# Feed-forward output projections in matmuls over 256 tokens instead of 512

## The edit

Every matmul of the output projections becomes two, over tokens 0 to 255 and 256 to 511, into the two halves of the same bank. Each of the two names the same 128x128 weights. Only `g2` has `token_parts = 2`; every other product stays as it was.

```diff
+    token_parts = 1
...
-                        return e.matmul(out, m.WL[:, s, c, 0:t.cols], H[:, k0 + c, :], start=False, stop=last)
+                        return self.product(e, out, m.WL[:, s, c, 0:t.cols], H[:, k0 + c, :], False, last)
...
-                        e.matmul(out, m.WH[:, s, c, 0:t.cols], H[:, k0 + c, :], start=(x == 0 and c == 0), stop=False)
-                        e.matmul(out, m.WH[:, s, c, 0:t.cols], L[:, k0 + c, :], start=False, stop=False)
+                        self.product(e, out, m.WH[:, s, c, 0:t.cols], H[:, k0 + c, :], x == 0 and c == 0, False)
+                        self.product(e, out, m.WH[:, s, c, 0:t.cols], L[:, k0 + c, :], False, False)
...
+    def product(self, e, out, weights, moving, first, last):
+        n = SEQ // self.token_parts
+        for part in range(self.token_parts):
+            tokens = slice(part * n, (part + 1) * n)
+            mm = e.matmul(out[:, tokens], weights, moving[:, tokens], start=first and part == 0, stop=last,
+                          skip_group_check=self.token_parts > 1)
+        return mm
...
             g2 = Gemm(m, DC // 2, tiles, vec_per_iter=4, rhs_ready=g1.s0, splits=2, squares=2)
+            g2.token_parts = 2
```

## The program it belongs to

```python
def swiglu(x, w_in, w_out):
    a, b = jnp.split(x @ w_in, 2, axis=-1)
    return (jax.nn.silu(a) * b) @ w_out          # w_out: 2816 x 1024

h = h + 0.5 * swiglu(rmsnorm(h, g_ff1[i]), w_ff1_in[i], w_ff1_out[i])
...
h = h + 0.5 * swiglu(rmsnorm(h, g_ff2[i]), w_ff2_in[i], w_ff2_out[i])
```

## Baseline

| | before |
|---|---|
| time, median of 2 runs | 3402.94 us (3402.30 to 3403.57) |
| span of the profiled execution, one of these runs | 3401.4 us |
| PE (matmul) busy | 3301.1 us, 97%, 16322 matmuls |
| PEld (weight load) busy | 2611.0 us, 77%, 16322 loads |
| VectorE, ScalarE, GpSimd busy | 54%, 33%, 41% |
| share of PE in the chain that ended last | 83% |
| granted TensorE clock | 9 tenths or more in 39 of 40 slices, 8 in one |

### One profiled run, no edit

One profiled execution on the slowest core, in us unless ns is written; L12 is line 12 of the kernel. 1 busy time (PEld: TensorE's weight loads), 2 busy tenths in 40 slices (PEclk: granted clock), 3 DMA queues, 4 the chain that ended last, 5 costly groups with the idle time before them and its releaser, 6 DMA issues.

```text
span 3401.4 us, 44063 instructions
## 1 busy us (share of the span) xinstructions
PE 3301.1 (97%) x16322; PEld 2611.0 (77%) x16322; DVE 1848.6 (54%) x2928; ACT 1113.3 (33%) x1836; POOL 1385.9 (41%) x691
## 2 busy tenths in 40 slices
PE   9999999999999999999999999999999999999998
PEld 7888877778888788887777888887776666777676
DVE  5532378875433464234888643335545648575753
ACT  4222234422222422223443222223234642344332
POOL 4444454444444344444544444443242223322342
PEclk9999999999999999999999999999999989999999
DMA  5333332244433334333313443344642222322221
GB/s 147 93 116 92 106 88 66 60 122 135 131 89 110 102 120 146 88 102 95 81 44 101 127 133 91 94 155 124 212 131 60 59 57 68 60 46 69 84 86 50
DMA packets 632956, 335.01 MB, mean 98 GB/s; under 512 B 97774, under 2 KB 622703, under 8 KB 631247
## 3 DMA queue, kind: packets, MB, share of 16 engines
q1 hardware_dynamic: 608062, 286.80, 30.4%
q10 hardware_dynamic: 23680, 44.32, 3.6%
q0 software_dynamic: 1040, 1.57, 0.1%
HBM read 308.65 MB, written 23.98 MB: 98 GB/s over the span
## 4 chain that ended last, share of the span: by engine, by line
PE 83%; DVE 11%; issue 3%; ACT 2%; POOL 0%; DVEq 0%; DMA 0%; ACTq 0%; POOLq 0%
PE ps L345 25%; PE ps L334 25%; PE ps L346 24%; PE ps L1138 2%; PE ps L1172 1%; PE ps L1162 1%; DVE UH L440 1%; PE ps L520 1%; DVE TURN L449 1%; DVE UL L443 1%; DVE ps L864 1%; DVE UL L855 0%; DVE SS L452 0%; DVE PRE L385 0%; PE ps L1289 0%
## 5 line engine op out<-in xcount | busy, mean ns | idle before, releaser
L270 POOL TENSOR_TENSOR WL<-RAW,WH 128x1024 fp32r<-128x1024 f32 (+4 forms) x606 | 1297.3, 2142 | 1977.3 <-ACT WH L292 1976.7
L345 PE MATMUL ps<-UH,WH 128*128 128x512 f32 x3056 | 1218.5, 399 | 48.1 <-DVE UL L855 16.4
L346 PE MATMUL ps<-UL,WH 128*128 128x512 f32 x3056 | 1195.8, 391 | 0.0
L292 ACT ACTIVATE WH<-RAW 128x1024 fp32r<-128x1024 f32 (+4 forms) x605 | 571.0, 945 | 1170.6 <-PE ps L334 1126.7
L334 PE MATMUL ps<-UH,WL 128*128 128x512 f32 x3056 | 802.7, 394 | 0.7 <-POOL WL L270 0.7
L345 PEld LDWEIGHTS ps<-UH,WH 128*128 128x128 f32 x3056 | 574.5, 188 | 206.5 <-issue 43.9
L334 PEld LDWEIGHTS ps<-UH,WL 128*128 128x128 f32 x3056 | 570.0, 187 | 132.9 <-issue 12.5
L346 PEld LDWEIGHTS ps<-UL,WH 128*128 128x128 f32 x3056 | 574.8, 188 | 121.4 <-issue 4.5
L345 PE MATMUL ps<-HH,WH 128*128 128x512 f32 x704 | 273.9, 389 | 0.0
L346 PE MATMUL ps<-HL,WH 128*128 128x512 f32 x704 | 273.9, 389 | 0.0
L385 DVE TENSOR_TENSOR PRE<-ps,R 128x512 f32<-128x512 f32 x144 | 99.4, 691 | 293.1 <-PE ps L334 289.4
(11 more groups left out here) (447 smaller groups left out, 3441.1 us busy)
## 6 DMA issues: line engine op xcount, KB each, us to landing
RAW<-w_ff_in SPq DMA_DIRECT2D x176, 512.0 KB, 3.8
RAW<-w_in SPq DMA_DIRECT2D x72, 512.0 KB, 3.9
RAW<-w_ff_out SPq DMA_DIRECT2D x64, 384.0 KB, 3.4
RAW<-w_ff_out SPq DMA_DIRECT2D x64, 320.0 KB, 3.1
RAW<-d_w_in SPq DMA_DIRECT2D x24, 512.0 KB, 3.8
CM<-cm_dram ACTq DMA_DIRECT2D x8, 1088.0 KB, 10.5
RAW<-b_w_in SPq DMA_DIRECT2D x17, 512.0 KB, 3.7
RAW<-w_out SPq DMA_DIRECT2D x16, 512.0 KB, 3.8
```

The costliest lines, as they stand in the source:

```text
L270: e.tensor_tensor(m.WL[:, s, 0:k, :], m.RAW[:, r, 0:k, :], m.WH[:, s, 0:k, :].bitcast(F32), ALU.subtract).then_inc(m.low_ready.sem, 1)
L292: e.activation(m.WH[:, s, 0:k, :], m.RAW[:, r, 0:k, :], ACT.Copy).then_inc(m.high_ready.sem, 1)
L345: e.matmul(out, m.WH[:, s, c, 0:t.cols], H[:, k0 + c, :], start=(x == 0 and c == 0), stop=False)
L346: e.matmul(out, m.WH[:, s, c, 0:t.cols], L[:, k0 + c, :], start=False, stop=False)
```

## Expected

TensorE was taken to bound the output projections; the added matmuls cost 28 us at 120 ns a half or 70 us at 130 ns, and 33 us was taken, giving 3436 us, range 3420 to 3485.

## Timing with the edit

The edit cost 0.79% of the run time.

| | before | changed |
|---|---|---|
| time, median | 3402.94 us | 3432.16 us (3431.81 and 3432.51) |
| ratio to before, 95% interval | | 1.0079 (1.0063 to 1.0096) |
| span of the profiled execution | 3401.4 us | 3430.0 us |

The kernel is 29.2 us slower, 0.8%. The top of the profile page after shows where to look: 2112 more matmuls and loads, PE and PEld busier, the other engines as before.

What follows compares the result with a forecast made beforehand.

Steps and rivals of the forecast that it cites:

- TensorE bounds the stretch, so its extra time lands on the end: Output projections: TensorE is busy for all of a 4.08 us unit, so whatever a matmul costs more lengthens the kernel.
- 2112 × 13.3 ns = 28 us: Output projections: 2112 added matmuls each cost 13.3 ns that don't shrink with columns, 28 us at 120 ns a half.
- A load takes 0.83 ns a column, about 107 ns, and not the 188 ns of its record: Weight loads of the projections: 107 ns for 128 columns, the rest of the 188 ns record being latency.
- Load and half matmul come out nearly level: Split output projections: weight load and half matmul take about equally long, 120 to 130 ns.
- The way to slower: Half matmuls each wait for a whole 188 ns load: 370 us more, 3773 us; slower by over 2% had chance 0.22.

## Afterwards

### Why the time came out as forecast, and what the forecast had wrong

**The main cause.** The change gives each 128x128 weight block two matmuls with a load each instead of one, and at full width each of the two takes longer than half of the whole. A matmul over 256 tokens takes 113.3 ns when only 64 of its 128 weight columns (output features) are computed, which is half of the 226.7 ns of one over 512; it takes 117.8 ns with 112 columns and 120.0 ns with the 128 of the changed kernel. The 6.7 ns between 113.3 and 120.0 ns, twice in each of 2112 products (a product is one matmul of the kernel before), are 28.2 us of the 29.2 us measured. Splitting in two costs nothing by itself: with 64 columns the split kernel took 3402.06 us beside 3404.06 us of the unsplit one with full weights, and an unsplit matmul isn't faster with narrow weights (226.7 ns with 8 columns, lines below).

**TensorE bounds the stretch, so its extra time lands on the end: right.** The output projections went from 226.7 to 240.0 ns a product, 28.2 us in all, and the span grew by 28.6 us. The waits of ScalarE and VectorE for these matmuls grew by 28 us each, without any further effect.

**2112 × 13.3 ns = 28 us: the size right, the reason wrong.** The forecast took 512 columns at one a cycle, 213.3 ns, and called the rest of the 226.7 ns a cost of each matmul that doesn't shrink with it. That step fails: a whole matmul keeps its 226.7 ns with weights 8 columns wide, and with weights 64 columns wide a half takes half of it. What a half takes beyond that, 6.7 ns at full width, goes with the width of its weights, and two of them come to the same 13.3 ns a product. As far as the runs show, that is luck: with full weights alone, 13.3 ns for each matmul would describe 512 and 256 tokens alike, and only narrower weights tell the two apart. The size also holds only for this cut: in 384 and 128 tokens, with as many matmuls and as many loads, a product took 286.7 ns (3528.25 us) and not 240.

**A load takes 0.83 ns a column, about 107 ns, and not the 188 ns of its record: right.** With each product cut into four pieces of 128 tokens, too short to cover it, full loads followed each other every 111.7 ns; with loads of 64 columns the same pieces came every 60.0 ns. The Trainium skill, in "TensorE: Matmul & The Clock Gate", section "LDWEIGHTS (loading the stationary operand)", gives a load in ns as its columns divided by 1.2, an estimate of 106.7 ns for 128; the 111.7 ns agree to 5 ns.

**"Load and half matmul come out nearly level": right, and it hid the question.** The forecast said 120 to 130 ns a half, and 120.0 ns were measured. Rows of the kernel before could not tell a load that is hidden from one that costs a little. The same page of the Trainium skill, section "Step-by-step: what each phase is for", says that loading the next weights takes no read bandwidth from the running matmul. In a stream of matmuls over 256 tokens the runs show each losing 4.5 ns with weights of 112 columns and 6.7 ns with 128; whether reading has to do with it they don't show.

**The way to slower, a matmul that waits for the whole 188 ns load record (3773 us): did not happen.** In the changed kernel a matmul starts 0.12 us after its load, while the load's record of 192 ns still runs. The clock had no part: the granted clock of the stretch is 1.00 before and after, the 2.4 GHz level.

**What stays open.** The width of the weights is also the number of output features, and the runs changed both at once. So they show that the cost comes with each piece and grows with its width, but they don't separate loading the weights from a cost that each matmul has for its output features; that it is the load is not shown. A cost of writing by the column streamed is out: the two halves stream the same columns into the same 128 features as the whole matmul, and take 13.3 ns more. A whole matmul of 512 tokens also keeps the same pace with 8 features and with 128: this is the timeline of the kernel before at its 8-column product, three times start to start in 0.68 us, 226.7 ns each.

```profile
450.46 0.39 PE L345 MATMUL ps<-UH,WH 128*8 128x512 f32 x1
450.68 0.39 PE L346 MATMUL ps<-UL,WH 128*8 128x512 f32 x1
450.91 0.39 PE L345 MATMUL ps<-UH,WH 128*8 128x512 f32 x1
451.14 0.39 PE L346 MATMUL ps<-UL,WH 128*8 128x512 f32 x1
```

### What to carry to other kernels

Where every matmul loads its own weights, count matmuls with their loads and not only columns: here a cut from 512 to 256 tokens cost 13.3 ns a product, a cut into four 220 ns. A remainder in a pace (226.7 against 213.3 ns) isn't a cost of each instruction until a second size shows it; change the tokens and the width of the weights separately before you multiply it. And a load row that is busy all the time says little by itself: it was so at 113.3 ns a half with narrow weights, where the loads cost nothing that can be seen, and at 111.7 ns a quarter with full ones, where they set the pace.

### What the runs showed of the hardware that was not expected

A whole fp32r matmul streams at 0.443 ns a token (226.7 ns for 512, 113.3 ns for 256), not at the 0.417 ns of one token a cycle at 2.4 GHz. The Trainium skill, "TensorE: Matmul & The Clock Gate", section "Back-to-back issue gap", gives the gap of isolated matmuls in ns as the tokens divided by 2.4 plus 2.5, an estimate of 215.8 ns for 512 and 109.2 ns for 256; in these streams the measured 226.7 ns and 113.3 ns decide.

The paces of the pieces whose load fits under them follow a simple fit, which is not a mechanism: the larger of 0.443 ns a token, and 0.417 ns a token plus 0.104 ns a weight column. It gives 113.3, 118.3 and 120.0 ns for 256 tokens with 64, 112 and 128 columns (measured 113.3, 117.8 and 120.0), 60.0 ns for 128 tokens with 64 columns (measured 60.0), and 226.7 ns for 512 tokens at any width (measured with 8 and with 128 columns). By this fit a whole matmul over 512 tokens is just long enough to take a full load for nothing. Pieces of 128 tokens with full weights lie outside it: there the pace, 111.7 ns, is about the length of a load. The cut into 384 and 128 tokens comes out as the sum of the two cases, 173.3 + 111.7 = 285.0 ns (measured 286.7).
